# A hybrid decoder layer on eight cores: another order of the steps behind the token products, 16 more weight panels left unsplit, `x` transferred first

## The edit

1. From the token products on, `STEPS` is written as a table of names (`MIXER_ON`). It holds the same steps. The 24 blocks keep their order; the panels and the small steps stand elsewhere between them: `key 1` moves behind `B 0`, an `own.qi` panel stands ahead of `tok 3`, the eight `score` steps are spread over two blocks and between panels, most `xtr`, `btr`, `logit`, `ptr`, `turn` steps are moved by up to a block, and `aturn 0` and `aturn 1` stand behind `y 3` where they stood among the first `ssm` panels.
2. `whole` looks in a table of 21 panels: the 5 of before, and 16 more: `own.qi.1`, `own.q1.2`, `own.z0.2`, `own.z0.3`, `own.z1.0`, `own.z1.1`, `own.z1.3`, `own.ga0.1`, `own.ga1.2`, `own.ga1.3`, `own.gs1.2`, and behind `x 15` `ssm.0.0`, `ssm.2.1`, `out.1.0`, `out.1.1`, `up2.0.1`.
3. `HOLD` grows from 10 steps to 57.
4. The 16 top-k rounds are given to ten blocks by `ROUNDS` (2 2 1 2 2 2 2 1 1 1).
5. At the start the four pieces of `x` are issued ahead of panel 1 (x0, w0, x1, x2, x3, w1, ...), ACT and DVE make all of `aH` and `aL` ahead of the splits of panels 1 and 2, and PE multiplies the tile `ones` with itself 28 times (`WARM`) into a bank that nothing reads, before its first product.

```diff
+WARM = 28
-LOGIT_AT, ATT_AT, TOP_ROUNDS = 11, 20, 2
-WHOLE_EVERY = 12
+ROUNDS = [0, 0, 2, 2, 1, 2, 2, 2, 2, 1, 1, 1, 0, 0, 0, 0, 0, 0, 0, 0, 0, 0, 0, 0]
...
+MIXER_ON = """
+tok.0 tok.1 sum.1 rt.1 tok.2 own.qi.0 tok.3 own.qi.1 own.qi.2 ki.0 key.0 own.qi.3 wi
...
+STEPS = [("up1", 0), ("up1", 1), ("sum", 0)] + [("up1", j) for j in range(2, 2 * KF)]
+STEPS += [("down1", j) for j in range(3 * KD)] + steps_of(MIXER_ON)
...
+WHOLE = {PANEL[s] for s in steps_of("""
+down2.1.0 down2.3.0 down2.5.0 down2.7.0 out.1.0 out.1.1 own.ga0.1 own.ga1.2 own.ga1.3 own.gs1.2 own.q1.2
+own.qi.1 own.z0.2 own.z0.3 own.z1.0 own.z1.1 own.z1.3 ssm.0.0 ssm.2.1 up2.0.1 up2.1.2
+""")}
 def whole(p):
-    return p >= FFN2 and p % WHOLE_EVERY == 0
+    return p in WHOLE
@@ sync
-                if k in (0, 2):
-                    load(k // 2)
-            for p in range(2, N_PANELS):
+                if k == 0:
+                    load(0)
+            for p in range(1, N_PANELS):
@@ scalar (vector likewise, with split_lo)
-                if k in (0, 3, 5):
-                    split_hi(k // 2 + 1)
+                if k == 0:
+                    split_hi(1)
+            split_hi(3)
@@ vector, steps B, x and C
-                    if MIX.index(step) >= 2:
-                        top_rounds(TOP_ROUNDS)
+                    top_rounds(ROUNDS[MIX.index(step)])
@@ tensor
+            pe.wait_ge(const_made, 1)
+            for _ in range(WARM):
+                mm(bank[7][:, 0:P], ones[:], ones[:], start=True, stop=True)
```

More of the change, by code:

```diff
@@ L128, in all_steps @@
[L128 to L144, removed]
@@ L147, with steps_of, table @@
-STEPS = all_steps()
+def steps_of(text):
+    return [tuple(int(a) if a.isdigit() else a for a in name.split(".")) for name in text.split()]
+def table(text):
+    pairs = [entry.split(":") for entry in text.split()]
+    return {steps_of(a)[0]: steps_of(b)[0] for a, b in pairs}
+MIXER_ON = """
+tok.0 tok.1 sum.1 rt.1 tok.2 own.qi.0 tok.3 own.qi.1 own.qi.2 ki.0 key.0 own.qi.3 wi
+B.0 turn.qi own.q0.0 own.q0.1 key.1 score.0 score.1 score.2 own.q0.2 score.3 score.4 own.q0.3
+C.0 score.5 own.q1.0 score.6 score.7
@@ new lines @@
+x.0 own.q1.1 own.q1.2 turn.q0 own.q1.3 cs
+x.1 btr.0
+x.2 csq.0 xtr.0 own.z0.0 cb.0 own.z0.1
+x.3 xtr.1 own.z0.2 turn.q1 own.z0.3
+B.1 xtr.2 own.z1.0 own.z1.1 turn.z0
+C.1 xtr.3 own.z1.2 own.z1.3
+x.4 btr.1 own.ga0.0 own.ga0.1 own.ga0.2 state.0
+x.5 turn.z1 own.ga0.3 own.z2.0 y.0 own.z2.1 csq.1
+x.6 own.z2.2 turn.ga0 xtr.4 cb.1 own.z2.3 xtr.5
+x.7 logit.0 gss.0 logit.1
+B.2 own.ga1.0 turn.z2 xtr.6 own.ga1.1 ptr.0
+C.2 logit.2 own.ga1.2 own.ga1.3 ptr.1 xtr.7 logit.3
+x.8 own.z3.0 turn.ga1 state.1 btr.2 own.z3.1 ptr.3
@@ new lines @@
+x.9 own.z3.2 ptr.2 y.1 own.z3.3 logit.4 logit.5 csq.2
+x.10 cb.2 pv.0 xtr.8 ptr.5 own.gs0.0 turn.z3 gss.1 own.gs0.1 ptr.4 own.gs0.2 own.gs0.3
+x.11 logit.6 logit.7 xtr.9
+B.3 xtr.10 turn.gs0 ptr.6 own.gs1.0 ptr.7
+C.3 own.gs1.1 own.gs1.2 att.0.0 pv.1 own.gs1.3 xtr.11
+x.12 att.0.1 state.2
+x.13 att.1.0 att.1.1 btr.3 y.2 turn.gs1 att.2.0 csq.3 att.2.1
+x.14 gss.2 xtr.12 cb.3
+x.15 att.3.0 xtr.13 att.3.1 ssm.0.0 ssm.0.1 xtr.14 xtr.15 ssm.1.0 ssm.1.1 ssm.2.0 ssm.2.1 state.3 ssm.3.0 y.3
+aturn.0 aturn.1 ssm.3.1 ssm.4.0 gss.3 ssm.4.1 ssm.5.0 ssm.5.1 ssm.6.0 ssm.7.0 ssm.6.1 ssm.7.1 sturn.0 out.0.0
@@ new lines @@
+out.1.0 sturn.1 out.0.1 out.1.1 out.2.0 out.3.0 out.2.1 out.3.1 oturn.0 oturn.1 up2.0.0 up2.0.1 rt.2 up2.1.0
+up2.1.1 up2.0.2 up2.0.3 up2.1.2 uturn.0 up2.1.3 up2.2.0 up2.2.1 uturn.1 up2.2.2 up2.2.3 down2.0.0 down2.0.1
+up2.3.0 up2.3.1 uturn.2 up2.3.2 up2.3.3 down2.1.0 down2.1.1 up2.4.0 up2.4.1 uturn.3 up2.4.2 up2.4.3 down2.2.0
+down2.2.1 up2.5.0 up2.5.1 uturn.4 up2.5.2 up2.5.3 down2.3.0 down2.3.1 up2.6.0 up2.6.1 uturn.5 up2.6.2 up2.6.3
+down2.4.0 down2.4.1 up2.7.0 up2.7.1 uturn.6 up2.7.2 up2.7.3 down2.5.0 down2.5.1 up2.8.0 up2.8.1 uturn.7 up2.8.2
```

14 lines of the change are left out of this document (11 added, 3 removed).

## The program it belongs to

```python
def reference(x, ...):                                   # DEPTH = 1
    x = x + 0.5 * swiglu(rms_norm(x, ffn1_norm), ffn1_w_gate, ffn1_w_up, ffn1_w_down)
    x = x + hybrid_mixer(rms_norm(x, mix_norm), w_in, conv_w, conv_b, dt_bias, a_log, d_skip,
                         ssm_norm, w_branch_ssm, w_branch_attn, w_out)
    x = x + 0.5 * swiglu(rms_norm(x, ffn2_norm), ffn2_w_gate, ffn2_w_up, ffn2_w_down)
    return rms_norm(x, final_norm)

def hybrid_mixer(h, ...):
    z, xbc, dt_raw, q, k, v, q_idx, k_idx, w_idx, g_ssm, g_att = split(h @ w_in)
    y_ssm = mamba2_branch(z, xbc, dt_raw, ...)   # causal conv, SiLU, chunked scan, gated group norm
    y_att = dsa_branch(q, k, v, q_idx, k_idx, w_idx)  # index score, top 128 keys, softmax attention, ALiBi
    merged = sigmoid(g_ssm) * (y_ssm @ w_branch_ssm) + sigmoid(g_att) * (y_att @ w_branch_attn)
    return merged @ w_out
```

## The kernel as it stood

| | us |
|---|---|
| median of 3 runs (842.44 to 850.78) | 846.71 |
| the profiled execution | 841.26 |
| its span, core 4, the slowest of 8 (835.5 to 839.5) | 839.5 |
| TensorE busy | 780.3 |
| VectorE busy | 503.9 |
| ScalarE busy | 413.9 |
| GpSimd busy | 112.1 |
| mean granted TensorE clock of core 4, share of full | 0.970 |

### Profiler output for the unedited kernel

How to read it: one execution, slowest core, us unless ns; L and a number is a source line. 1 busy time by engine, 2 the same in 40 slices (tenths; PEclk the granted TensorE clock), 3 DMA queues, 4 the chain that set the end, 5 groups by cost and what they waited for, 6 DMA issues and landing times.

```text
span 839.5 us, 9565 instructions; the slowest of 8 cores (835.5 to 839.5 us)
## 1 busy us (share of the span) xinstructions
PE 780.3 (93%) x3560; PEld 625.0 (74%) x3560; DVE 503.9 (60%) x648; ACT 413.9 (49%) x545; POOL 112.1 (13%) x134
## 2 busy tenths in 40 slices
...
GB/s 240 92 106 96 101 100 101 81 96 92 84 94 94 93 99 86 105 91 108 98 196 107 120 150 165 162 140 164 126 103 133 202 261 272 345 324 308 344 332 67
DMA packets 35806, 127.54 MB, mean 152 GB/s; under 512 B 4192, under 2 KB 4512, under 8 KB 35760
## 3 DMA queue, kind: packets, MB, share of 16 engines
...
q10 hardware_dynamic: 144, 0.02, 0.0%
HBM read 126.64 MB, written 0.26 MB: 151 GB/s over the span
## 4 chain that ended last, share of the span: by engine, by line
PE 69%; DVE 21%; ACT 4%; issue 3%; DMA 2%; SPq 0%; POOL 0%; ACTq 0%; DVEq 0%
PE bank L1384 17%; PE bank L1385 17%; PE bank L1386 17%; DVE wL L980 9%; PE bank L1415 5%; PE bank L1416 4%; ACT wH L707 3%; DVE yc L1015 2%; PE bank L1502 2%; DMA raw<-w 2%; DVE score L1001 1%; DVE top L1000 1%; PE bank L1412 1%; PE bank L1569 1%; PE bank L1576 1%
## 5 line engine op out<-in xcount | busy, mean ns | idle before, releaser
L980 DVE TENSOR_TENSOR wL<-raw,wH 128x1024 fp32r<-128x1024 f32 (+2 forms) x235 | 288.3, 1246 | 214.6 <-ACT wH L707 213.6
L707 ACT ACTIVATE wH<-raw 128x1024 fp32r<-128x1024 f32 (+2 forms) x235 | 236.8, 1039 | 79.6 <-PE bank L1386 63.0
L1384 PE MATMUL bank<-aH,wH 128*128 128x512 f32 (+1 forms) x568 | 230.9, 406 | 21.2 <-DVE wL L980 16.3
L1385 PE MATMUL bank<-aL,wH 128*128 128x512 f32 (+1 forms) x568 | 224.3, 395 | 0.0
L1386 PE MATMUL bank<-aH,wL 128*128 128x512 f32 (+1 forms) x568 | 224.1, 395 | 0.0
L1384 PEld LDWEIGHTS bank<-aH,wH 128*128 128x128 f32 x568 | 109.9, 193 | 51.4 <-DVE wL L980 10.7
L1385 PEld LDWEIGHTS bank<-aL,wH 128*128 128x128 f32 x568 | 109.7, 193 | 26.3 <-issue 2.4
L1386 PEld LDWEIGHTS bank<-aH,wL 128*128 128x128 f32 x568 | 109.2, 192 | 25.2
L1415 PE MATMUL bank<-wH,aS 128*128 128x512 f32 x174 | 70.0, 402 | 3.9 <-DVE wL L980 2.1
L1385 PE MATMUL bank<-hL,wH 128*128 128x512 f32 x176 | 69.8, 396 | 0.0
L1384 PE MATMUL bank<-hH,wH 128*128 128x512 f32 x176 | 69.8, 396 | 0.0
...
## 6 DMA issues: line engine op xcount, KB each, us to landing
...
gains<-gains ACTq DMA_DIRECT2D x1, 16.0 KB, 6.5
```

The costliest lines, as they stand in the source:

```text
L707: A(wH[SPLIT_OF[p]][:, 0:WIDTH[p]], raw[SLOT_OF[p]][:, 0:WIDTH[p]], ACT.Copy).then_inc(hi_done, 1)
L980: V.tensor_tensor(wL[SPLIT_OF[p]][:, 0:WIDTH[p]], raw[SLOT_OF[p]][:, 0:WIDTH[p]], wH[SPLIT_OF[p]][:, 0:WIDTH[p]].bitcast(F32), ALU.subtrac ...
L1384: mm(out, h, rh(b), start=first and b == 0, stop=False)
L1385: mm(out, h, rl_(b), start=False, stop=False)
```

## Forecast, written ahead of the run

It took PE as bound up to 400 us, DVE from 433 to 540, chains from 565 to 660, then transfers and matmuls at once. 3.7 - 0.8 + 9.8 + 5.1 + 0.5 = 18.3 us off 846.7 gave 828.4 (812 to 842).

## Measured

Faster: a run takes 3.3% less time than it did.

The changed kernel takes 818.3 us (median of 4 runs, 817.6 to 818.5) beside 846.9 us of the kernel before on the same chip: ratio 0.9665, 95% interval 0.9639 to 0.9692. Forecast were 828.4 us (812 to 842). By the profiled executions it is 841.3 to 817.6, 23.7 us less; by the medians 28.5 less.

The account below looks back on a forecast made before the run.

Parts of the forecast that it names:

- Start, -3.7: Start of the kernel: `sum 0` comes at 28.6 us, 3.7 earlier, all of it carried on.
- 400 to 433, +0.8: Ahead of `B 0`: the 1.1 us wait stays, and the unsplit `own.qi.1` adds 0.8 us on PE.
- 433 to 660, -9.8 and -5.1: Mixer: 433 to 540 shrinks by 9.8 us with 4 of loss left, 565 to 660 by 5.1 with 8 left.
- New waits, 0: Slots of unsplit panels free later, so ACT may wait for landings: 0 beyond the 12 us of loss, bounds 0 and 41.
- the sign named for it: The prediction is wrong if ACT's waits for transfers between 433 and 691 come to 10 us or more.
- Behind `x 15`, -0.5: From `x 15` to the end: transfers set the time, so only 0.5 us is won; bounds -2 to +5.
- The medians: Whole kernel: the median stands 5.4 us above the profiled execution, so 823.0 became a forecast of 828.4.
- rivals, 1: Whole kernel: the order fills nearly all gaps and transfers aren't the bound, 816.6 us; chance 0.17.
- Rival 2: Before `x 15`: waits only move, 24 us or more of loss stays, no change, 841 us; chance 0.13.
- Rival 3: Before `x 15`: unsplit panels hold SP and ACT stops for landings, 4.1 us each, 857 us; chance 0.05.
- Rival 4: Last stretch: PE waits for panels, its clock halves in the tail, 8 us at most, 837 us; chance 0.05.

Follow-up runs that it names:

- kernel 1: The changed kernel without its 28 matmuls on `ones`: 818.2 us, ratio 0.9708.
- kernel 2: The kernel before with the new start only (matmuls on `ones`, `x` ahead of panel 1, the split order that goes with it): 838.4 us.
- kernel 4: The kernel before with the sixteen more unsplit panels and nothing else: 853.6 us, ratio 1.0125.
- kernel 3: The changed kernel with only the five unsplit panels of before: 821.6 us, ratio 0.9749.
- kernel 7: The kernel before with half of each transfer from panel 200 on left out: 853.6 us beside 855.7 for the kernel before, no execution of either counting.
- kernel 6: The changed kernel with half of each transfer from panel 200 on left out, all arithmetic kept: 815.1 us.

## Looking back

### Why the prediction was right or wrong

The sign and the range held; the forecast's own range (822 to 836) didn't. It was 10.1 us too high: 5.4 against the profiled execution (823.0 forecast, 817.6 measured) and 4.7 because it expected the changed kernel's median as far above its profiled execution as the kernel before has it.

- **Start, -3.7.** Measured -4.5 on the slowest cores; `sum 0` at 27.7 where 28.6 was taken and 27.8 was the lower bound. The bound was the right one: DVE's sum of squares ends there. The matmuls on `ones` don't decide it, as kernel 1 shows. What is carried to the end is 3.6 us by the profiles of kernel 2 and 4.2 by its times.
- **400 to 433, +0.8.** PE's loss ahead of `B 0` is 3.5 us on the slowest core after, 3.4 before, though ACT waits 9.4 us for a landing there now: the product of the unsplit `own.qi.1` ends at 409.2, the transfer into its slot is issued at 409.3 and lands at 414.8. In the old order a like wait costs PE 4.3 us in one place (kernel 4). The step came out, but its reason left the landing out.
- **433 to 660, -9.8 and -5.1.** This is the term that was mis-sized. I took 12 us of loss to stay; up to `x 15` 7.2 stayed on the slowest core and 2.7 on the median one. With the start's difference aside, `sum 0` to `x 15` shrank by 17.2 us where the steps gave 14.1. The half of it that I doubted most, 565 to 660 with its chains (8 of 15.4 to stay), all but vanished: from 546 to 636 PE is busy for 89.9 of 90 us. The 3.3 us of idle time that stayed from 423 to 546 are near the 4 taken; 1.9 us of idle time and 1.7 of clock came new from 636 to 669, where I had none. The prediction reasoned that ACT and DVE do a block's steps in the same order; but the order changed how much PE has to do between a chain's links. That this is what took the waits away is argued from kernel 3, in which half of the loss goes without relief for DVE's splits, and not shown chain by chain.
- **New waits, 0.** The number held and the sign named for it failed. ACT waits for landings 20.9 us from 425 to 700, more than the 10 that should have meant failure. PE pays little for them. Kernel 4, with 24.3 us of such waits, pays. So the sum of ACT's waits doesn't tell the price; the rows of kernel 4 show PE waiting for what stood in ACT's queue behind the waiting instruction.
- **Behind `x 15`, -0.5, for the reason that transfers set this stretch.** Measured -2.0 on the slowest cores. The reason was wrong for the kernel before: with half of each transfer from panel 200 on gone it takes as long (kernel 7). What set its end was PE's work and 18.8 us of loss up to `rt 2`; PE's timeline of the kernel before has the two longest waits there, for ACT's `tm` and DVE's `yS`:

```profile
703.74 1.94 PE L1502 MATMUL bank<-fold,tm 128*128 128x64 f32 x8 [4.55 <-ACT tm L761]
...
728.34 0.50 PE L1415 MATMUL bank<-wH,yS 128*128 128x512 f32 x1 [2.26 <-DVE yS L1052]
```

  It is right for the changed kernel (kernel 6). The losses up to `rt 2` fell by some 10 us, five unsplit panels cost 3.8 on PE, and the rest was given back: the landings of panels 161 to 239, on the slowest core 122 us from the first to the last (1.57 us a panel, the 1.56 of the bound rather than the 1.62 taken), now hold PE from `up2 10` on, on most cores. Forecast and measurement came near each other here by luck, by two errors of opposite sign.
- **The medians.** The forecast added the 5.4 us by which the kernel before's median stood over its profiled execution. The changed kernel's median stands 0.8 us over its own. That step failed, and cost 4.7 us of the 10.1. The kernel before's own 842.6 in the first batch stands only 1.3 us over the 841.3, so the 5.4 were no property of the kernel; what made them isn't on record.

Of the rivals, 1 (816.6: more gaps filled, transfers not the bound) is the nearest to the time, and its first half is what happened: a loss of 2.7 instead of 12 on the median core, 7.2 on the slowest. Its second half isn't: transfers do hold the end now. Its nearness is in part luck, as it starts from the same 846.7; from the profiled execution it makes 811.2, 6.4 too low where the forecast was 5.4 too high. Rival 2 fell: the waits went. Rival 3 fell for this kernel, and its mechanism shows in kernel 4, at +11.0 us. It was to decide from 39 us of loss; from `tok 0` to `x 15` that kernel loses 8.4 + 29.4 = 37.8 us, 1.7 more than before the edit, and PE's 8.4 us of added work come on top. Rival 4 is there in small: a clock of 0.66 over 10 us costs 3.4 us, where I had 8 at most.

Not settled: what in the order takes the 17.5 us that go without the unsplit panels (the moved chains or the two rounds behind `x 5`; a kernel with the old rounds wasn't run), whether the eleven unsplit panels ahead of `x 15` are worth anything to the slowest core, and whether more unsplit panels in the tail would help, where ACT and DVE lie between landing and PE.
